# HGRN's slot window joined with the first three mLSTM slots, in a two-block float32 kernel on one core

### What does this kernel compute?

```python
hg_q, hg_f, hg_i, hg_g, ml_qk, ml_v, ml_if, ml_o, mb_z, mb_xbc, mb_dt, gate_pre = split(h @ w_in)
o_hg = hgrn2_scan(silu(hg_q), log_f, hg_i)            # 8 heads, key and value width 128
y_hg = rmsnorm(o_hg) * silu(hg_g)
qk   = silu(causal_dwconv(ml_qk));  h_ml = mlstm_scan(q_m, k_m, ml_v, i_pre, log_f_m)   # 4 heads
y_ml = rmsnorm(h_ml) * sigmoid(ml_o)
xbc  = silu(causal_dwconv(mb_xbc)); y_ssd = ssd_scan(xs, dt, A, Bm, Cm)                 # 16 heads
y_mb = rmsnorm((y_ssd + mb_d * xs) * silu(mb_z))
gates = sigmoid(gate_pre)
mixed = gates[0] * (y_hg @ w_br_hg) + gates[1] * (y_ml @ w_br_ml) + gates[2] * (y_mb @ w_br_mb)
x = x + mixed @ w_out                                  # then a gated feed-forward
```

### Which lines change?

The order of the twelve slots that carry mLSTM's output gate (`o`) and SSD's convolved input (`x`) changes. HGRN's window takes the first three of them (`o`, `o`, `x`), mLSTM's keeps 13. Round 1 of HGRN has a slot ahead of level 8 as well, round 2 ahead of levels 7 and 8. The places that counted from mLSTM's first slot count from the last `o` slot. The total number of slots is the same.

```diff
-_order = "xoxoxoxxoxxx"
+_order = "ooxxoxxoxxxx"
...
-    (BLK2 + first, n) for first, n in ((0, 24), (24, 16), (40, 20), (60, 4), (64, 4)))
+    (BLK2 + first, n) for first, n in ((0, 27), (27, 13), (40, 20), (60, 4), (64, 4)))
+LAST_O_SLOT = BLK2 + 24 + LAST_O
...
-    LEVEL_SLOTS = ((1, 2, 3, 4, 5, 7), (1, 2, 3, 4, 5, 6, 7), (1, 2, 3, 4, 5, 6))
+    LEVEL_SLOTS = ((1, 2, 3, 4, 5, 7), (1, 2, 3, 4, 5, 6, 7, 8), (1, 2, 3, 4, 5, 6, 7, 8))
...
-        st.go(W_MLSTM[0] + LAST_O + 2 - st.p)
+        st.go(max(LAST_O_SLOT + 2, W_MLSTM[0] + 10) - st.p)
...
-        wait_evac(dve, W_MLSTM[0] + LAST_O, ("act_taken",))
+        wait_evac(dve, LAST_O_SLOT, ("act_taken",))
```

### What does the profiler show before the change?

How to read it: one execution, slowest core, us unless ns; L and a number is a source line. 1 busy time by engine, 2 the same in 40 slices (tenths; PEclk the granted TensorE clock), 3 DMA queues, 4 the chain that set the end, 5 groups by cost and what they waited for, 6 DMA issues and landing times. The chain is left out here.

```text
span 1176.1 us, 22504 instructions
## 1 busy us (share of the span) xinstructions
PE 1108.1 (94%) x9384; PEld 1050.0 (89%) x9384; DVE 757.1 (64%) x988; ACT 605.9 (52%) x784; POOL 0.2 (0%) x4
## 2 busy tenths in 40 slices
PE   6999999998999998999897899899998998999997
PEld 6899998978999997899897899889997988999996
DVE  6356666676555555788687535964546767777775
ACT  5465545346444444678464624645454445554554
POOL 0000000000000000000000000000000000000000
PEclk9999999999999998999898899999999999999999
DMA  7432434454555553335343233343443454554550
GB/s 287 177 109 109 179 133 155 179 206 152 189 179 178 183 194 123 144 144 180 108 145 109 101 115 144 134 153 117 171 162 126 179 183 160 181 208 181 178 179 37
DMA packets 26967, 184.39 MB, mean 157 GB/s; under 512 B 3064, under 2 KB 3592, under 8 KB 5128
## 3 DMA queue, kind: packets, MB, share of 16 engines
q1 hardware_dynamic: 26312, 181.38, 43.0%
q10 hardware_dynamic: 576, 1.85, 0.5%
HBM read 182.17 MB, written 1.05 MB: 156 GB/s over the span
## 5 line engine op out<-in xcount | busy, mean ns | idle before, releaser
L281 DVE TENSOR_TENSOR wlo<-raw,whi 128x2048 fp32r<-128x2048 f32 x170 | 388.9, 2291 | 228.2 <-ACT whi L274 223.8
L286 PE MATMUL pp<-XH,whi 128*128 128x256 f32 x1696 | 487.0, 287 | 5.7 <-DVE P L404 3.2
L286 PE MATMUL pp<-XL,whi 128*128 128x256 f32 x1696 | 482.2, 284 | 0.0
L286 PE MATMUL pp<-XH,wlo 128*128 128x256 f32 x1696 | 481.8, 284 | 0.0
L274 ACT ACTIVATE whi<-raw 128x2048 fp32r<-128x2048 f32 x170 | 323.8, 1910 | 61.6 <-PE pp L286 42.5
L286 PEld LDWEIGHTS pp<-XH,whi 128*128 128x128 f32 x1696 | 327.5, 193 | 11.9 <-DVE P L404 3.8
L286 PEld LDWEIGHTS pp<-XL,whi 128*128 128x128 f32 x1696 | 327.6, 193 | 0.7
L286 PEld LDWEIGHTS pp<-XH,wlo 128*128 128x128 f32 x1696 | 327.5, 193 | 0.0
L286 PE MATMUL pp<-Y,whi 128*128 128x256 f32 x480 | 87.2, 283 | 0.4 <-DVE HF L419 0.2
L1590 ACT ACTIVATE Y<-P 128x256 fp32r<-128x256 f32 x44 | 18.4, 419 | 132.7 <-DVE P L1623 132.7
L286 PEld LDWEIGHTS pp<-Y,whi 128*128 128x128 f32 x480 | 75.1, 192 | 0.9 <-DVE HF L419 0.5
(11 more groups left out here) (298 smaller groups left out, 1296.3 us busy)
## 6 DMA issues: line engine op xcount, KB each, us to landing
raw<-stream SPq DMA_DIRECT2D x170, 1024.0 KB, 4.8
P<-gains ACTq DMA_DIRECT2D x3, 512.0 KB, 3.4
X<-xt SPq DMA_DIRECT2D x2, 512.0 KB, 4.6
out<-P SPq DMA_DIRECT2D x4, 256.0 KB, 2.0
C<-consts SPq DMA_DIRECT2D x1, 345.5 KB, 11.8
P<-rows_w ACTq DMA_DIRECT2D x1, 272.0 KB, 2.8
U<-poolw SPq DMA_DIRECT2D x1, 256.0 KB, 10.5
PC<-cols SPq DMA_DIRECT2D x1, 177.0 KB, 5.4
```

The lines of the kernel that those rows point to most:

```text
L281: dve.tensor_tensor(wlo[:, slot, :], raw[:, slot, :], whi[:, slot, :].bitcast(F32), ALU.subtract).then_inc(lo_ready, 1)
L286: done = pe.matmul(dst, a, b, start=first and n == 0, stop=last and n == 2, **kw)
```

### What were the times without the change?

| what | value |
|---|---|
| median time | 1178.35 us (1177.29 to 1178.81) |
| profiled execution: time, span | 1177.84 us, 1176.1 us |
| mean granted TensorE clock | 0.977 |
| TensorE matmul busy | 1108.1 us, 94% |
| VectorE busy, ScalarE busy | 757.1 us (64%), 605.9 us (52%) |
| starts of successive passes of a slot in the second block (510.05, 510.17 us) | 0.12 us apart |
| `wlo` of one slot, VectorE, line 281 | 2291 ns |
| `whi` of one slot, ScalarE, line 274 | 1910 ns |
| a convolution's multiply-add on 128x255, VectorE, line 1607 (feed-forward) | 477 ns |

### What was expected?

The prediction took TensorE to bound this stretch, so idle time and clock count. Its terms, -7.8, -4, -1.5, +2 and 0 us, summed to about -11.3 us, giving 1167 us, range 1160 to 1175 us.

### Did it help?

The edit hardly moved the run time (-0.25%).

The changed kernel takes 1175.16 us (median of 20 runs, 1171.66 to 1178.02); the kernel before, timed with it, takes 1177.90 us (1175.70 to 1179.03). The ratio is 0.9975, 95% interval 0.9968 to 0.9982: 2.7 us faster, where 11 us had been forecast.

What follows compares the result with a forecast made beforehand.

Steps and rivals of the forecast that it cites:

- three stops ahead of HGRN's levels removed: Ahead of round 1's level 8 and round 2's levels 7 and 8: 5.8 us slots remove all three stops, -7.8 us.
- clock regained behind them: Behind HGRN's three stops: most of the 3.4 and 2.6 us lost to a lower clock comes back, -4 us.
- the stop at mLSTM's start grows: At mLSTM's start: VectorE's convolution eviction, about 2.9 us, partly beside ScalarE's tanh, lengthens the 3.03 us stop, +2 us.
- convolution stops behind the heads: In mLSTM's tail: convolutions that stopped TensorE for 1.55 us now come ahead of the output gating, -1.5 us.
- the stop at SSD's start grows: At SSD's start: it hangs on the last slot's eviction, in the same place as before, so 0 us.
- no amount of work changes: Whole stretch: the change alters no amount of work, so only TensorE's idle time and clock count; no size of its own.
- The way to a slower kernel that the prediction named: HGRN's levels: extra slot shares delay later steps about 3 us, mLSTM's start 5 us; near 1182 us, chance of slower 0.07.

### Why was the prediction wrong?

The main cause: the new slot order put a convolution's eviction, 2.42 us of VectorE, ahead of the head weights `lm_w` in two of mLSTM's four heads (`lm_w` are the weights that TensorE needs next). TensorE stopped 1.99 and 1.88 us for them and then ran for a while at the lower of its two clock levels. mLSTM's heads went from 70.2 to 79.0 us and gave back 8.8 of the 11.0 us won in HGRN. With the two evictions moved behind `lm_w` and nothing else changed, the kernel took 1166.66 us (ratio to the kernel before 0.9915, interval 0.9899 to 0.9932) and the heads 70.0 us; with the new order alone, in the old windows, it took 1185.90 us (1.0077, 1.0061 to 1.0094) and the heads 78.8 us.

| term | predicted, us | measured in the traces, us |
|---|---|---|
| three stops ahead of HGRN's levels removed | -7.8 | -7.8 |
| clock regained behind them | -4 | -4.0 |
| the stop at mLSTM's start grows | +2 | +1.0 |
| mLSTM's heads | not counted | +8.8 |
| convolution stops behind the heads | -1.5 | -0.6 |
| the stop at SSD's start grows | 0 | +1.3 |

The measured clock term is what is left of -11.0 us up to mLSTM's first product, after -7.8 for the stops, -0.2 for shorter stops at HGRN's value products and +1.0 at mLSTM's start. The rows leave out a few tenths between the stops; the spans differ by 1.9 us.

- **The step that failed** is the one that went from "no amount of work changes" to a sum that followed the new order only at mLSTM's start and behind its heads, and put nothing down for the heads between. In the old order the slot taken out ahead of `lm_w` in the second to fourth head was an `o`, which costs VectorE nothing, and a convolution came behind it. By the trace of before, the third head's `lm_w` was ready 0.46 us before TensorE came for it, too little to hold 2.42 us. The missed term is 8.8 us, of which 3.9 us are stops; most of the rest is the clock behind them: 0.85, 0.81, 0.88 and 0.78 in the four stretches of 10 us from 710 to 750 us, against 1.00 in the kernel before and in the kernel with the evictions moved. These four stretches add up to 6.8 us of lost clock, more than the 4.9 us that the stops leave; against them, the stretch with the first head's products, 670 to 680 us, lost 1.2 us less than before (0.83 against 0.71).
- **HGRN's levels** went as forecast: the three stops, of 1.93 to 3.00 us, are gone, as a slot of 5.8 us is longer than each; VectorE and ScalarE had time for their shares of it. The clock stayed at 1.00 where it had been 0.66 and 0.74.
- **mLSTM's start:** forecast was that a convolution's eviction by VectorE, new there, would delay it partly beside ScalarE's tanh, by 2 us. It is in series: ScalarE's tanh itself waits for the convolution (2.78 us idle, released by the convolution, whose six operations took 2.42 us and not the 2.9 us reckoned). The stop still grew by only 1.02 us, because the activation table for tanh was loaded earlier, in the eviction of an `o` slot: 2.42 - 1.28 = 1.14 us. With another order of the same windows, in which that slot is a convolution, the load stood in the chain and TensorE stopped 5.42 us.
- **Behind the heads:** three stops for convolutions (0.70, 1.55 and 0.98 us) became two (0.69 and 1.91 us). That the 1.55 us one would simply go, for -1.5 us, was wrong: two convolutions still meet the output gating.
- **SSD's start:** forecast was no change, as the start hangs on the last slot's eviction in the same place. It does, but no `o` slot follows mLSTM's square root any more, so the load of the table for tanh, 1.28 us, now stands there; the stop went from 2.11 to 3.38 us. The Trainium skill, ScalarE: Activation LUTs, section "What ACT_TABLE_LOAD costs", gives 1283 ns for the load and 1380 ns of drain with it for every switch. The trace agrees on the load, 1.28 us; it shows no drain beside it, since the load begins 0.01 us after the instruction before it ends and the next one 0.02 us after the load.

The way to a slower kernel that the prediction named, the extra shares of ScalarE and VectorE delaying HGRN's later steps, did not show: the stops ahead of HGRN's value products are 1.46 us in both rounds, where they were 1.54 and 1.56 us.

### What carries over to other kernels?

Where in-order engines share one program order, a change of what fills the slots changes what stands ahead of every small step between them. For each such step read the margin from the trace (when its result is ready, when the consumer comes) and set it against the costliest share that can now come first; here 0.46 us against 2.42 us. A stop of TensorE can cost as much again in clock behind it (here 3.9 us of stops came with some 4.9 us more), so price both, and where the order must change, put the short step that others wait for ahead of the long one that nobody waits for.

### What was not expected of the hardware?

Whether the clock falls behind a stop does not follow from the length of the stop alone. The same stop of 2.1 us at the start of the second block, in code that none of these kernels changes, left a clock of 0.83 behind it in the traces of the kernel before and of the changed kernel, and of 1.00 in those of the three variants of the changed kernel (the two evictions moved; the new order in the old windows; another order in the new windows). In the changed kernel:

```profile
499.50 0.27 PE L1156 MATMUL pm<-C,R 4*128 4x4 f32 x1 [2.08 <-DVE R L1201]
```

```profile
500.00:510.00 10.00, 10.00 (x77) 9.97 (x77) 8.41 (x10) 9.14 (x14) 0.00 (x0) 0.83 0.40 120
...
780.00:790.00 10.00, 5.85 (x42) 5.33 (x42) 6.89 (x6) 6.44 (x8) 0.00 (x0) 1.00 0.27 113
```

In the kernel with the evictions moved:

```profile
499.75 0.27 PE L1156 MATMUL pm<-C,R 4*128 4x4 f32 x1 [2.09 <-DVE R L1201]
```

```profile
500.00:510.00 10.00, 10.00 (x93) 9.97 (x92) 8.44 (x9) 9.02 (x14) 0.00 (x0) 1.00 0.38 116
```

In that kernel TensorE then ran ahead only to stop 0.85 us for VectorE, until 519.16 us. The changed kernel does not have this stop, and its same product came at 519.48 us. From the first stop's end to that product it took 19.98 us in the changed kernel and 19.41 us here: of the 1.7 us that a clock of 0.83 takes from 10 us, only about 0.6 us remained as time.

The 3.38 us stop at SSD's start left the clock at 1.00 (780 to 790 us), the 1.99 us one did not. Such falls may be part of why the changed kernel's 20 runs spread over 6.4 us, while the four with the evictions moved spread over 0.7 us. The changed kernel's slowest run, 1178.02 us, had a mean clock of 0.974, and its two fastest, 1171.66 and 1171.68 us, 0.980 and 0.981. But runs at 0.980 took up to 1175.70 us, so the clock is not all of it, and where in the span it fell is known for the profiled run alone. The Trainium skill, TensorE: Matmul & The Clock Gate, section "What's actually happening", says that the number of matmuls at the lower clock at a kernel's start varies between runs of one kernel. The traces agree in kind, for a stop inside the kernel: 0.83 and 1.00 behind the same stop.
